# A transformer layer on eight cores: weight rows of two matrices dealt among the partitions 16 apart

**Trace summary.** One profiled execution on the slowest core, in us unless ns is written; L12 is line 12 of the kernel. 1 busy time (PEld: TensorE's weight loads), 2 busy tenths in 40 slices (PEclk: granted clock), 3 DMA queues, 4 the chain that ended last, 5 costly groups with the idle time before them and its releaser, 6 DMA issues.

```text
span 842.8 us, 6991 instructions; the slowest of 8 cores (836.1 to 842.8 us)
## 1 busy us (share of the span) xinstructions
PE 693.7 (82%) x2552; PEld 418.9 (50%) x2552; DVE 560.5 (67%) x469; ACT 320.6 (38%) x335; POOL 5.0 (1%) x18
## 2 busy tenths in 40 slices
PE   5978989999999999697687778657787778877876
PEld 1643333369857784133454545435455445444553
DVE  3767767657568783317869776776667766666675
ACT  2441010041312220004264546345556665556563
POOL 1000000000000000000000000000000000000000
PEclk9869878787789999899598898798999999999999
DMA  8999999999999999999999999999999999999997
GB/s 263 342 341 339 335 332 346 342 339 334 339 343 337 336 341 340 341 340 295 335 339 344 339 337 345 337 340 329 338 339 336 335 337 342 338 338 327 337 336 237
DMA packets 39095, 280.52 MB, mean 333 GB/s; under 512 B 4371, under 2 KB 4499, under 8 KB 5142
## 3 DMA queue, kind: packets, MB, share of 16 engines
q1 hardware_dynamic: 38752, 279.72, 98.4%
q10 hardware_dynamic: 310, 0.36, 0.1%
HBM read 279.54 MB, written 0.52 MB: 332 GB/s over the span
## 4 chain that ended last, share of the span: by engine, by line
DMA 62%; PE 29%; DVE 4%; ACT 3%; issue 1%; SPq 1%; ACTq 0%; DVEq 0%
DMA raw<-w_up 21%; DMA raw<-w_dn 18%; DMA raw<-w_ada 15%; PE ps L1093 5%; DMA raw<-w_ckv 4%; DMA raw<-w_uk 4%; PE ps L1034 4%; PE ps L1057 3%; DVE split L839 2%; PE ps L975 2%; PE ps L949 2%; ACT split L524 2%; PE ps L997 2%; PE ps L1146 1%; PE ps L937 1%; PE ps L1070 1%
## 5 line engine op out<-in xcount | busy, mean ns | idle before, releaser
L839 DVE TENSOR_TENSOR split<-raw,split 128x2048 fp32r<-128x2048 f32 x111 | 253.6, 2291 | 117.0 <-ACT split L524 116.5
L524 ACT ACTIVATE split<-raw 128x2048 fp32r<-128x2048 f32 x111 | 211.7, 1912 | 162.3 <-DMA raw<-w_up 96.1
L659 DVE SCALAR_TENSOR_TENSOR acc<-raw,csil,acc 128x1024 f32<-128x1024 f32 x169 | 216.9, 1283 | 57.0 <-DMA raw<-w_ada 50.6
L1146 PE MATMUL ps<-split,h_parts 128*128 128x512 f32 x192 | 90.0, 469 | 59.9 <-DVE split L839 56.8
L1146 PE MATMUL ps<-split,small 128*128 128x512 f32 x256 | 104.7, 409 | 41.3 <-DVE split L839 41.2
L1147 PE MATMUL ps<-split,small 128*128 128x512 f32 x256 | 100.3, 392 | 0.0
L1146 PEld LDWEIGHTS ps<-split,h_parts 128*128 128x128 f32 x192 | 42.3, 220 | 91.7 <-issue 51.4
L1147 PE MATMUL ps<-split,h_parts 128*128 128x512 f32 x192 | 85.0, 443 | 0.0
L1146 PEld LDWEIGHTS ps<-split,small 128*128 128x128 f32 x256 | 48.0, 187 | 69.4 <-issue 61.1
L975 PE MATMUL ps<-raw,feat 128*128 128x512 f32 x128 | 73.1, 723 | 0.0
L1164 PE MATMUL ps<-raw,feat 128*64 128x512 f32 x128 | 58.8, 602 | 0.0
(11 more groups left out here) (176 smaller groups left out, 562.9 us busy)
## 6 DMA issues: line engine op xcount, KB each, us to landing
raw<-w_ada SPq DMA_DIRECT2D x95, 1024.0 KB, 28.6
raw<-w_up SPq DMA_DIRECT2D x64, 1024.0 KB, 9.3
raw<-w_dn SPq DMA_DIRECT2D x64, 1024.0 KB, 9.2
raw<-w_wo SPq DMA_DIRECT2D x16, 1024.0 KB, 28.6
raw<-w_uq SPq DMA_DIRECT2D x6, 1024.0 KB, 25.8
feat<-xt SPq DMA_DIRECT2D x4, 1024.0 KB, 12.2
raw<-w_cq SPq DMA_DIRECT2D x4, 1024.0 KB, 32.7
raw<-w_ckv SPq DMA_DIRECT2D x4, 1024.0 KB, 33.0
```

The lines of the kernel that those rows point to most:

```text
L524: A(parts_of(x)[0], src, ACT.Copy).then_inc(hi_done, 1)
L659: op_ = V.scalar_tensor_tensor(out=to, in0=src[:, k], scalar=csil[:, 0, row:row + 1], in1=to, op0=ALU.mult, op1=ALU.add)
L839: V.tensor_tensor(low, src, high.bitcast(F32), ALU.subtract).then_inc(lo_done, 1)
L1146: M(o, st, low[:, cols], start=first, stop=False)
```

**Timings so far.**

- time, median of 3 runs: 841.42 us (841.23 to 841.89)
- the profiled execution: time, span of its slowest core: 844.63 us, 842.8 us
- spans of the eight cores: 836.1 to 842.8 us
- TensorE, VectorE, ScalarE busy: 82%, 67%, 38%
- bytes moved by the profiled core: 280.52 MB, mean 333 GB/s

**Task.**

```python
def sublayer(x, c_act, w_ada, b_ada, g_pre, g_post, fn):
    shift, scale, gate = jnp.split(c_act @ w_ada + b_ada, 3, axis=-1)
    h = rmsnorm(x, g_pre) * (1 + scale[:, None, :]) + shift[:, None, :]
    return x + gate[:, None, :] * rmsnorm(fn(h), g_post)

c_act = jax.nn.silu(c)                       # c: 2048
x = sublayer(x, c_act, ada_w[0, 0], ..., mla_mixer)      # ada_w: 2 x 2048 x 6144
x = sublayer(x, c_act, ada_w[0, 1], ..., lambda h: jnp.square(jax.nn.relu(h @ w_up)) @ w_down)
                                             # w_up: 2048 x 8192, w_down: 8192 x 2048, all f32
```

**Change tried.** Row q of an adaLN or down-projection unit in HBM no longer goes to partition q. The source is read as (j, e) with e of 16, in the order e, j: partition 8e + j takes row 16j + e. The sum over the partitions is unchanged if the other factor is permuted alike. For the adaLN units that is c: a 128 x 128 permutation `pick`, made on GpSimd, multiplies the 16 columns of c on TensorE, and VectorE copies the product back before the silu is taken. For the down-projection it is the hidden values: ScalarE writes the up-projection's result to `up_rows` with its columns permuted within each 128. All other units are read as before. The last unit, an adaLN one, is still read in two halves. The counts on the `consts` semaphore rise by two (left out below, with the other `affine_select` calls that they stand between).

```diff
+DEALT, DEAL = ("ada", "dn"), 16
...
+DEALT_WHOLE = [x for x in ORDER if x[0] in DEALT and x != HALVED]
...
+    pick = latent[:, 0:P]
...
             src = units[x[0]][x[1]]
-            if x != HALVED:
+            if x[0] in DEALT:
+                src = src.rearrange("(j e) n -> e j n", e=DEAL)
+            if x in DEALT_WHOLE:
+                sp.dma_start(raw[:, u % RAW, :], src).then_inc(raw_full[u % RAW], 16)
+            elif x != HALVED:
                 sp.dma_start(raw[:, u % RAW, 0:src.shape[1]], src).then_inc(raw_full[u % RAW], 16)
             else:
                 for k in (0, 1):
                     half = slice(1024 * k, 1024 * k + 1024)
-                    sp.dma_start(raw[:, u % RAW, half], src[:, half]).then_inc(half_full[k], 16)
+                    sp.dma_start(raw[:, u % RAW, half], src[:, :, half]).then_inc(half_full[k], 16)
...
     def _(pool):
         G = nc.gpsimd
+        G.memset(pick, 0.0).then_inc(consts, 1)
+        pool.wait_ge(consts, 1)
+        G.affine_select(out=pick.rearrange("p (e j) -> p e j", e=DEAL), in_=pick.rearrange("p (e j) -> p e j", e=DEAL),
+                        compare_op=ALU.not_equal, fill=1.0, base=0, pattern=[[-1, DEAL], [-DEAL, P // DEAL]],
+                        channel_multiplier=1).then_inc(consts, 1)
...
-        act.wait_ge(par_full, 16)
+        act.wait_ge(pick_out, 1)
         A(csil[:, 1, :], pcol[:, C_C:C_C + KT], ACT.Exp, scale=-1.0).then_inc(c_exp, 1)
...
-            A(up_rows[:, b, :], ps[:, 2 + b, :], ACT.Copy).then_inc(up_out, 1)
+            A(up_rows[:, b, :].rearrange("p (k e j) -> p k j e", k=4, e=DEAL),
+              ps[:, 2 + b, :].rearrange("p (k j e) -> p k j e", k=4, e=DEAL), ACT.Copy).then_inc(up_out, 1)
...
         V.memset(ones[:], 1.0).then_inc(ones_done, 1)
+        dve.wait_ge(pick_ps, 1)
+        V.tensor_copy(pcol[:, C_C:C_C + KT], ps[:, 2, 0:KT]).then_inc(pick_out, 1)
...
+        dve.wait_ge(pick_out, 1)
         dve.wait_ge(c_exp, 1)
...
+        pe.wait_ge(par_full, 16)
+        pe.wait_ge(consts, 2)
+        M(ps[:, 2, 0:KT], pick, pcol[:, C_C:C_C + KT], start=True, stop=True).then_inc(pick_ps, 1)
         pe.wait_ge(ones_done, 1)
...
+        pe.wait_ge(pick_out, 1)
         for k in range(KT):
             op_ = nc.tensor.transpose(ps[0:OWN, 2 + k // 4, k % 4 * P:(k % 4 + 1) * P], feat[:, k, 0:OWN], ident[:])
```

More of the change, by code:

```diff
@@ L257, in trunk @@
     own_ps, own_out = sem("own_ps"), sem("own_out")
+    pick_ps, pick_out = sem("pick_ps"), sem("pick_out")
     half_full = [sem(f"half_full{k}") for k in (0, 1)]
@@ L352, in _ @@
         G.memset(mask_v.bitcast(F32), 0.0).then_inc(consts, 1)
-        pool.wait_ge(consts, 6)
+        pool.wait_ge(consts, 8)
         G.affine_select(out=ident[:], in_=ident[:], compare_op=ALU.not_equal, fill=1.0, base=0,
@@ L359, in _ @@
                         pattern=[[-1, P]], channel_multiplier=1).then_inc(consts, 1)
-        pool.wait_ge(consts, 9)
+        pool.wait_ge(consts, 11)
         G.affine_select(out=two_eye[:], in_=two_eye[:], compare_op=ALU.not_equal, fill=1.0, base=-OWN,
@@ L364, in _ @@
                         pattern=[[-1, P]], channel_multiplier=1).then_inc(consts, 1)
-        pool.wait_ge(consts, 11)
+        pool.wait_ge(consts, 13)
         G.affine_select(out=fold[:], in_=fold[:], compare_op=ALU.not_equal, fill=1.0, base=OWN,
@@ L403, in _ @@
         act.wait_ge(mask_full, 16)
-        act.wait_ge(consts, 13)
+        act.wait_ge(consts, 15)
         A(mask_v[0:1, :], mask_row, ACT.Copy).then_inc(mask_done, 1)
@@ L753, in _ @@
         dve.wait_ge(rot_read, 2)
-        dve.wait_ge(consts, 13)
+        dve.wait_ge(consts, 15)
         for r in range(4):
@@ L949, in _ @@
             M(ps[:, 7, :], ones[:], sq_ring[:, k % 2, :], start=k == 0, stop=k == KT - 1).then_inc(sq_ps, 1)
-        pe.wait_ge(consts, 13)
+        pe.wait_ge(consts, 15)
+        pe.wait_ge(pick_out, 1)
         for k in range(KT):
```

**Outcome.** Run time went up by 30.5%.

The kernel after takes 1102.7 us (median of 4 runs, 1093.27 to 1111.64) against 841.33 us before, 261 us more. Two of the four runs after were in a slower state of the chip; the two fast ones alone (1093.27 and 1101.24) give 1.305 times the time of before, 95% interval 1.301 to 1.309, which is 256 us more. The forecast was 836 us. Spread over the 160 adaLN and down-projection units, 256 to 261 us are 1.60 to 1.63 us for each.

The account below looks back on a forecast made before the run. The weight stream was taken to bound the kernel. From 841.33 us before, half of a possible 10 us on the dealt units was taken off, with little added: 836 us predicted, range 824 to 846.

Parts of the forecast that it names:

- The stream bounds the kernel: Whole kernel: the weight stream, 279.54 MB at mostly 327 to 346 GB/s, sets the time; last chain 62% DMA.
- The change moves only which rows go where: Dealt units: no byte or transfer removed; neighbouring groups of eight partitions get rows 16 apart, so engines may read neighbouring rows together.
- Spacing costs bandwidth: Kernel start: feature tiles with pieces 32 KB apart come at 230 to 232 GB/s, units at 339; called weak evidence.
- The gain of 5 us: The 160 dealt units: half of the 10 us that a rate 2.1% higher would give, an estimate.
- The best slice of 346 GB/s: Weight stream: best slices are 2.1% above 339 GB/s; that rate on the dealt units would give 10 us and 831 us.
- Little is added by pick, its waits and the permuted write: Before the adaLN scalars about 1 us, plus 16 small ScalarE operations beside the stream; nothing should reach the end.
- The way to the other side: Dealt units: 128 KB jumps per engine and slower three-level issue; a rate 1% lower gives 847 us; slower 0.19.

**Why the prediction was wrong.**

The main cause of the 256 to 261 us is the outer level of 16 in the source of the dealt transfers, not the rows that they read. With the kernel before reading 16 groups of eight neighbouring rows, the time was 1111.4 us, and with 128 rows 128 KB apart 853.4 us, where before took 856.0. In a kernel that only loads, a transfer of 16 groups of eight rows ran at 226 GB/s where 128 straight rows ran at 336 and 32 groups of four at 339. The difference of 1.55 us per 1 MB unit (1.44 to 1.66 over the cores), times 160 units, is 249 us (230 to 266).

The mechanism that fits is on the written side. Groups of partitions share a way into the SBUF of about 26.5 GB/s: in the loading kernel, four engines on partitions 4 apart moved 107 GB/s, on partitions 32 apart 52, and on four neighbours 27. If each of 16 engines carries eight neighbouring partitions, engines four apart write partitions 32 apart at the same moment and halve each other; sixteen engines held on partitions 8 apart ran at 203 GB/s. That the changed transfer is given to the engines in this way is inferred, since no trace names the engine of a packet.

Point by point:

- **The stream bounds the kernel: right.** It is why the error cost so much. All 279.54 MB still had to come, at 257 instead of 332 GB/s, with nothing to hide behind.
- **The change moves only which rows go where, so only HBM can tell the difference: wrong, and the step that failed.** The forecast even imagined an engine for each eight neighbouring partitions, but it took that to be so before as well, and looked only at the side that is read. It gave the side that is written no term at all. The place of the rows is without effect (853.4 us with jumps of 128 KB against 856.0), and the shape of 16 groups, with its eights of rows left neighbours, costs all of it (1111.4 us). In the loading kernel, stages with one and the same source pattern differ by four times when only the partitions written change (107, 52 and 27 GB/s).
- **Spacing costs bandwidth, by the slow start at 230 to 232 GB/s: wrong for this change.** Rows 128 KB apart came at 333 GB/s later in the stream, and with rows 256 KB apart in the dealt units the whole kernel read at 335 GB/s. The start is a weak witness: a kernel that reads straight neighbouring rows from its first transfer on also falls to 242 GB/s at a full share, between 6 and 8 us, and on core 0 of the kernel before the same spaced feature tiles came at 293 GB/s between 2 and 4 us.

```profile
4.00:6.00 2.00, 0.00 (x0) 0.00 (x0) 1.00 1.07 295
6.00:8.00 2.00, 0.00 (x0) 0.00 (x0) 1.00 1.02 242
```

- **The gain of 5 us: not there.** With 32 in the place of 16, which deals the rows too but at full rate, the kernel took 840.7 us against 841.9, ratio 0.9988 (0.9975 to 1.0000). Reading the units straight from weights stored in the dealt order took 856.7 against 856.0. The best slice of 346 GB/s was most likely scatter of a stream at its limit and no sign of what another order could reach.
- **Little is added by pick, its waits and the permuted write: right.** The silu started 0.3 us later, the ScalarE write went from 580 to 1086 ns, and with the units read straight all of it together cost nothing that shows (ratio 1.0006, 0.9986 to 1.0025).
- **The way to the other side, 1% on the dealt units and 847 us: the wrong mechanism and some 50 times too small.** Jumps cost nothing, and the issue of a three-level transfer, 537 ns instead of 328, is as slow with 32 groups (535 ns), where the time is that of before. By the forecast's own 5 us for each per cent, this way gives 846.4 us rather than 847; the range ended at 846, so it left no room for a rate on the dealt units that falls by more than 1%.

What could have warned: the pattern's outer level went from 128 to 16. The Trainium skill, "SBUF — State Buffer", section "Door 1: The DMA port swizzle", gives partitions 4 apart within a run of 32 different ports, partitions 32 apart the same one, and those 64 apart another. The loading kernel agrees (107, 52 and 27 GB/s for four engines on partitions 4 apart, 32 apart and neighbouring). "DMA: Bandwidth & Descriptors" of the Trainium skill, section "The descriptor swizzle", says that an ordinary transfer to 128 partitions gives each engine the eight partitions of one such port, 0 to 3 and 32 to 35 for the first. By these two, straight rows never meet, and eights of neighbours would. The rates of 336 and 226 GB/s agree. No run shows directly how 32 or 64 groups are given to the engines, only that they run at full rate.

The profile showed no idle engine to point to: the DMA share was 1.00 before and 1.01 after. What told was its quotient with the bytes: packets of 8 KB took 541 ns instead of 386 in the mean, and 558 instead of 309 in the median.

Two runs of the layer missed what shared ways foresaw. With the dealt units carried by eight engines that were to meet in pairs, the kernel took 1288.6 us, and 1217.4 when they were kept apart; some 1900 and 1100 were expected. A kernel that only loads shows a part of the reason for the first: such pairs, changing ways after two rows, ran at 212 GB/s of 213 on six cores, as if out of step, and at 135 and 131 GB/s on the other two. Why sixteen engines with four rows on each way stay at 226 GB/s isn't settled. The second miss, 1217 us instead of about 1100, may come from SyncE's issue of four transfers a unit, which has a large share of its last chain; this was not tried by itself:

```profile
DMA 67%; SPq 22%; PE 6%; DVE 3%; issue 1%; ACT 0%; DVEq 0%
```

**What to carry to other kernels.**

A DMA's pattern is more than a list of addresses: an outermost level of 16 cost a third of the rate here, most likely because it decides which engine feeds which partitions. Keep that level at 128, or at least at 32 groups of four partitions, which ran at full rate; if rows must be dealt coarser, deal them where the weights are laid out before the launch, which added no device time here. When a DMA-bound kernel changes a pattern, compare GB/s and the landing time of the touched transfers with those of untouched ones beside them; a DMA share near 1 says nothing of the rate.

**What the runs showed of the hardware that was not expected.**

- One engine on a way of its own moved 8 KB in 309 ns, 26.5 GB/s, and one way into the SBUF takes about as much: four engines on partitions 0 to 3 gave 27 GB/s together, eight on 0 to 7 gave 54, sixteen on 0 to 15 gave 109.
- Rows of 8 KB may lie 128 KB apart, or 256 KB within a group of four, without a loss that shows: 333 GB/s in the stretch from 60 to 200 us with the first, 335 GB/s over the span with the second.
- Pairs of engines on shared ways may settle out of step, or not: two rows and two rows on a way cost eight engines nothing on six cores deep in the queue (212 of 213 GB/s) and over a third on the other two (135 and 131), in one and the same execution. Four and four cost them 14% on core 0 (183) and up to 38% elsewhere (132).
- A way shared by engines on partitions 32 apart moved slightly less than one shared by neighbours: eight engines on partitions 8 apart gave 101 GB/s over four ways, sixteen on neighbouring partitions gave 109 over four.
